# Page tasks moved within the latent attention, and another opening of the front stage

**Trace summary.** One profiled execution on the slowest core, in us unless ns is written; L12 is line 12 of the kernel. 1 busy time (PEld: TensorE's weight loads), 2 busy tenths in 40 slices (PEclk: granted clock), 3 DMA queues, 4 the chain that ended last, 5 costly groups with the idle time before them and its releaser, 6 DMA issues. The chain is left out here.

```text
span 781.1 us, 12978 instructions; the slowest of 8 cores (763.5 to 781.1 us)
## 1 busy us (share of the span) xinstructions
PE 700.2 (90%) x4778; PEld 628.5 (80%) x4778; DVE 407.8 (52%) x932; ACT 344.6 (44%) x764; POOL 184.3 (24%) x197
## 2 busy tenths in 40 slices
PE   0889999999999999999999977999999799585896
PEld 0789999889999998988999945788888589445882
DVE  1667666332233323555545456688888453524634
ACT  2577676443423223444434345565465355103422
POOL 0101112110000101111111235656555343001340
PEclk9989999999999999999999989999999799698999
DMA  7755654468626262496443233011112400158611
GB/s 198 189 155 147 183 138 111 111 138 197 199 73 170 67 188 68 111 219 172 119 116 99 68 104 113 1 54 30 55 56 67 150 28 2 47 149 238 204 44 55
DMA packets 70806, 90.44 MB, mean 116 GB/s; under 512 B 9786, under 2 KB 55730, under 8 KB 70438
## 3 DMA queue, kind: packets, MB, share of 16 engines
q1 hardware_dynamic: 63656, 57.11, 27.5%
q0 software_dynamic: 6000, 30.80, 14.0%
q10 hardware_dynamic: 1088, 1.70, 0.9%
HBM read 84.31 MB, written 16.30 MB: 129 GB/s over the span
## 5 line engine op out<-in xcount | busy, mean ns | idle before, releaser
L107 PE MATMUL dil_J<-early_xT_hi,early_xd_hi 128*128 128x260 f32 (+5 forms) x480 | 160.2, 334 | 0.9 <-PEq L231 0.9
L108 PE MATMUL dil_J<-early_xT_lo,early_xd_hi 128*128 128x260 f32 (+5 forms) x480 | 149.3, 311 | 0.0
L109 PE MATMUL dil_J<-early_xT_hi,early_xd_lo 128*128 128x260 f32 (+5 forms) x480 | 149.3, 311 | 0.0
L107 PEld LDWEIGHTS dil_J<-early_xT_hi,early_xd_hi 128*128 128x128 f32 x480 | 90.4, 188 | 4.7 <-issue 1.1
L108 PEld LDWEIGHTS dil_J<-early_xT_lo,early_xd_hi 128*128 128x128 f32 x480 | 90.5, 189 | 3.5
L109 PEld LDWEIGHTS dil_J<-early_xT_hi,early_xd_lo 128*128 128x128 f32 x480 | 90.3, 188 | 1.9
L1463 POOL TENSOR_TENSOR mla_p_lo<-mla_p,mla_p_hi 128x512 fp32r<-128x512 f32 (+1 forms) x64 | 71.5, 1126 | 67.2 <-ACT mla_p_hi L1566 65.1
L107 PE MATMUL front_gp<-early_xT_hi,front_w 128*128 128x260 f32 x192 | 56.8, 296 | 2.2 <-ACT all_gates L385 2.2
L768 POOL DMA_DIRECT2D scr_oa<-dil_rec x22 | 14.0, 642 | 181.8 <-DVE dil_rec L1021 181.8
L131 POOL DMA_DIRECT2D all_raw<-in_w_in x26 | 23.2, 894 | 139.4 <-DVE front_w L493 113.3
L109 PE MATMUL front_gp<-early_xT_hi,front_w 128*128 128x260 f32 x192 | 55.0, 286 | 0.0
(11 more groups left out here) (319 smaller groups left out, 1836.9 us busy)
## 6 DMA issues: line engine op xcount, KB each, us to landing
all_raw<-in_w_in POOLq DMA_DIRECT2D x26, 512.0 KB, 5.1
dil_raw<-in_w_in SPq DMA_DIRECT2D x18, 512.0 KB, 5.2
front_xin<-in_x SPq DMA_DIRECT2D x16, 512.0 KB, 6.4
all_raw<-in_w_in SPq DMA_DIRECT2D x16, 512.0 KB, 4.8
out_oraw<-in_w_out SPq DMA_DIRECT2D x8, 512.0 KB, 4.7
out_win_sample<-in_state_win POOLq DMA_DIRECT2D x2, 1984.0 KB, 14.1
mla_window<-scr_hs SPq DMA_DIRECT2D x12, 256.0 KB
mla_window<-in_state_win SPq DMA_DIRECT2D x9, 256.0 KB
```

Source lines behind the costliest of these rows:

```text
L107: pe.matmul(out, w[0], x[0], start=first, stop=False)
L108: pe.matmul(out, w[0], x[1], start=False, stop=False)
L109: return pe.matmul(out, w[1], x[0], start=False, stop=last)
```

**Starting point.**

| what | us |
|---|---|
| median of 3 runs | 784.18 |
| lowest and highest run | 782.54, 788.27 |
| the profiled execution, its own time | 782.89 |
| the profiled execution, span of the slowest core | 781.1 |
| spans of the 8 cores | 763.5 to 781.1 |
| TensorE matmuls busy in the span | 700.2 (90%) |
| VectorE, ScalarE, GpSimd busy | 407.8, 344.6, 184.3 |

**Computes.**

```
xn = rms_norm(x, g_pre)
qa, ka, va, za, cq, ckv, kpe, zb, ma, mb = split(xn @ w_in)
A  = dilated sliding-window attention of qa, ka, va
B  = latent attention of cq, ckv, kpe        # the sample group also attends to the paged cache:
     ckv_past = cache_ckv[page_table];  kpe_past = cache_kpe[page_table]
     s_past   = q_lat . ckv_past + q_pe . kpe_past
m  = sigmoid(ma) * ((A * silu(za)) @ w_proj_a) + sigmoid(mb) * ((B * silu(zb)) @ w_proj_b)
y  = x + rms_norm(m @ w_out, g_post)
```

**Modification.** The page tasks (turning the gathered pages and computing their scores) were listed for ticks 56 to 65 of the latent attention, with their preparation 10, 9 and 1 ticks ahead of the first; they are now listed for ticks 51 to 60. In the front, one row of g_pre is loaded in place of the broadcast; TensorE spreads it over the partitions with two matmuls against a row of ones, and ScalarE copies the result out, ahead of the first tile's squares. The loads of the second and the third token tile wait until the second and the fourth part of the weights have landed. The first tile's high and low parts are made between the two halves of the weight split and ahead of the second tile's squares. The first projection is listed one slot earlier and turns the second tile halfway through. Three matmuls whose result nobody reads are added ahead of it.

```diff
--- before.py
+++ after.py
@@ -161,7 +161,9 @@
 
 
         raw = gates[:, :, :].rearrange("p j n -> p (j n)")[:, 0:KC * LAT].rearrange("p (c n) -> p c n", c=KC)
+        grow = gates[:, :, :].rearrange("p j n -> p (j n)")[0:1, KC * LAT:KC * LAT + D + P]
         ident_in, g_in, consts, rest_in = m.sem("ident_in"), m.sem("g_in"), m.sem("consts"), m.sem("rest_in")
+        row_set, g_spread, g_put = m.sem("row_set"), m.sem("g_spread"), m.sem("g_put")
         x_in = [m.sem(f"x_in{b}") for b in range(2)]
         w_in = [m.sem(f"w_in{b}") for b in range(KC // 2)]
         gw_in = [m.pool_sem(f"gw_in{b}") for b in range(2)]
@@ -254,9 +256,12 @@
                     sp.dma_start(cs[0:TOK - whole * P, whole, :, :], t["rope_rows"][whole * P:TOK]).then_inc(rest_in, 16)
 
                 load(0)
-                sp.dma_start(g[:, :], t["g_pre"].partition_broadcast(P)).then_inc(g_in, 16)
+                sp.dma_start(grow[:, 0:D], t["g_pre"].rearrange("(o n) -> o n", o=1)).then_inc(g_in, 16)
                 sp.dma_start(ident[:, :], t["ident"]).then_inc(ident_in, 16)
+
+                sp.wait_ge(w_in[1], 16)
                 load(1)
+                sp.wait_ge(w_in[3], 16)
 
                 def store_nat(i):
 
@@ -404,15 +409,14 @@
                         turned_out(i - STORE)
                     for j in gates_in(i - 1, 1):
                         gate_out_of(j)
-                    if i == 2:
-                        for c in range(4, KC):
-                            split_weights(c)
-                        high(0)
-                    if i < TILES:
-                        square(i)
                     if i == 1:
                         for c in range(4):
                             split_weights(c)
+                        high(0)
+                        for c in range(4, KC):
+                            split_weights(c)
+                    if i < TILES:
+                        square(i)
                     if i == GATE_SLOT - 1:
                         gate_high(0)
                         gate_high(1)
@@ -426,12 +430,15 @@
                             first_high()
 
                 load_weights()
+                for half in range(2):
+                    act.wait_ge(g_spread, half + 1)
+                    act.activation(g[:, half * 512:(half + 1) * 512], pj[half][:, :], ACT.Copy).then_inc(g_put, 1)
                 each_slot(body)
 
             @block.vector
             def _(dve):
                 dve.memset(eps[:, :], EPS).then_inc(eps_set, 1)
-                dve.wait_ge(g_in, 16)
+                dve.memset(grow[:, D:D + P], 1.0).then_inc(row_set, 1)
                 half = ROPE // 2
 
                 def norm(i):
@@ -439,6 +446,8 @@
                     dve.wait_ge(rooted, i + 1)
                     dve.reciprocal(stat[b][r, 2:3], stat[b][r, 1:2]).then_inc(inverted, 1)
                     dve.wait_ge(inverted, i + 1)
+                    if i == 0:
+                        dve.wait_ge(g_put, 2)
                     dve.scalar_tensor_tensor(xn[b][r, :], xin[b][r, :], stat[b][r, 2:3], g[r, :], ALU.mult, ALU.mult)\
                         .then_inc(xn_ready, 1)
 
@@ -507,15 +516,14 @@
                     if FULL <= i - STATS < TILES:
                         key_sums(i - STATS)
                     next_gate_low(i - 1, 1)
-                    if i == 2:
-                        for c in range(4, KC):
-                            split_weights(c)
-                        low(0)
-                    if i < TILES:
-                        norm(i)
                     if i == 1:
                         for c in range(4):
                             split_weights(c)
+                        low(0)
+                        for c in range(4, KC):
+                            split_weights(c)
+                    if i < TILES:
+                        norm(i)
                     if i == GATE_SLOT - 1:
                         gate_low(0)
                         gate_low(1)
@@ -530,6 +538,18 @@
 
             @block.tensor
             def _(pe):
+                pe.wait_ge(g_in, 16)
+                pe.wait_ge(row_set, 1)
+                for half in range(2):
+                    pe.matmul(pj[half][:, :], grow[:, D:D + P], grow[:, half * 512:(half + 1) * 512],
+                              start=True, stop=True).then_inc(g_spread, 1)
+
+                def spare(count):
+
+                    for _ in range(count):
+                        pe.matmul(gp[:, :], grow[:, D:D + P], grow[:, 0:512], start=True, stop=True)
+
+                spare(2)
                 pe.wait_ge(ident_in, 16)
 
                 def turn(i):
@@ -548,7 +568,11 @@
                     out, x = pj[i % 2][0:rows_of(i), :], [place(h, i) for h in range(2)]
                     for c in range(KC):
                         if i == 0:
+                            if c == 0:
+                                pe.wait_ge(g_put, 2)
                             pe.wait_ge(w_lo, c + 1)
+                            if c == KC // 2:
+                                turn(1)
                         if full(i):
                             last = split_matmul(pe, out[:, cols], [x[h][:, c, :] for h in range(2)],
                                                 [w[h][:, c, cols] for h in range(2)], c == 0, c == KC - 1)
@@ -579,9 +603,10 @@
                     last.then_inc(gate_ready, 1)
 
                 def body(i):
-                    if i == PROJECT:
+                    if i == TURN_X + 1:
+                        spare(1)
                         project(0)
-                    if 0 <= i - TURN_X < TILES:
+                    elif 0 <= i - TURN_X < TILES:
                         turn(i - TURN_X)
                     if 0 <= i - TURN < TILES:
                         turn_latents(i - TURN)
@@ -1319,7 +1344,7 @@
             SIDE[at + MERGE_TICKS[-1] + 1].append(("turn", tile))
 
         def page_tick(k):
-            return (H - 1) * NU + 12 * k // 10
+            return (H - 2) * NU + 3 + 5 * k // 4
 
         SIDE[page_tick(0) - 10] += [("uk", 0)]
         SIDE[page_tick(0) - 9] += [("uk", 1)]
```

**After the run.** The kernel now needs 4.0% more time.

| what | before | changed |
|---|---|---|
| median, us | 784.37 (6 runs) | 824.1 (6 runs) |
| lowest and highest run, us | 782.54, 791.75 | 810.88, 831.7 |
| ratio to the kernel before, 95% interval | 1 | 1.040 (1.034 to 1.046) |
| span of core 1 in the profiled run, us | 781.1 | 803.4 |
| core 1: start of the dilated stage, us | 167.6 | 166.1 |

The kernel became 4% slower, by about 31 us; the span of core 1 grew by 22.3 us.

The account below looks back on a forecast made before the run. The prediction took TensorE to bound the kernel almost everywhere the change acts, with idle time in the opening. It summed 784.2 - 6 (front) + 2 (page move) = 780 us, range 772 to 787.

Parts of the forecast that it names:

- Where the gain and the loss would lie: Whole kernel: reordering work where TensorE is busy saves nothing; only its idle time counts, in the opening; page tasks don't shrink.
- is bound by TensorE: After the first projection's start: TensorE bounds what follows, so 5 to 7.5 us of the front's gain should reach the end.
- The stall: Ticks 51 to 54: page copies behind two VectorE maxima of 636 ns each stall TensorE 1 to 2 us in three or four ticks.
- about 2 us lost: Latent attention's page ticks: net loss of about 2 us, from stalls in ticks 51 to 54 less what late ticks give back.
- The time that the late ticks were to give back: Late ticks, now without page work: limited by the exponentials, they return only part of the stalls' time.
- strongest case for slower, at 790 us: Late spread row leaves the front 2 us gain; copies stall TensorE 6 us or more and lower its clock: 790 us.
- I take 6: Front: 6 us gained, from 5 to 7.5 us expected to reach the end through an earlier first projection.
- 15.5 to 17.5 us forecast: Front: forecast start of the first projection, which started at 24.89 us before.
- about 8 to 9.5 us: Front: forecast time for the spread row of g_pre to be in place.

**Why the prediction was wrong.**

The prediction was 780 us, no change beyond 1%; the kernel became 4% slower.

The main cause: the page tasks (small matmuls whose results ScalarE and VectorE copy out, each one half) now stand in the ticks that also hold the maxima of the last head, and VectorE takes the maxima ahead of the copies of the pages, which TensorE needs at once in the next tick. On core 1 TensorE waited four times for these copies, 1.77 to 2.67 us each, and behind them its granted clock was at half for most of the time: 0.52 from 640 to 645 us, 0.51 from 655 to 660 us, 0.50 from 660 to 675 us. With the page tasks moved and nothing else changed the kernel took 1.041 times as long as before; with the whole change and VectorE's copies put ahead of its maxima it took 1.000 times.

- *Where the gain and the loss would lie* (only idle time of TensorE counts; the page tasks gain nothing by moving): right. The move brought nothing even with VectorE's copies put first. But that what follows the first projection "is bound by TensorE" was wrong, as the point on the front shows.
- *The stall* (1 to 2 us in three or four of the ticks 51 to 54, for copies behind two maxima): right in its mechanism, a little short in its size; four waits, 8.3 us in all. One more wait was overlooked: the latent queries now stand right behind the queries of the last head, 2.1 us. It is no part of the loss of 4%, as the kernel with the copies first keeps it and takes 1.000 times as long as before; whether it costs a few microseconds was not tried by itself.
- *The price of the page move, "about 2 us lost"*: this is the step that failed. The page ticks and the rest of the latent attention took 25.5 us more on core 1 (77.40 against 51.90 us), 9.1 us of it idle and 16.4 us longer matmuls, at a granted clock of 0.70 in place of 0.93. The time that the late ticks were to give back does not show in that sum. The prediction named the clock only as part of its strongest case for slower, at 790 us, and there too it was priced at a few microseconds. The trace of before had a row to price it by: from 615 to 625 us, behind a wait of 5.4 us for GpSimd, the granted clock is 0.50 to 0.53 (rows below). A wait of 2 us in each of several ticks in a row was to be priced with the matmuls that follow it at half speed, not by itself.
- *The front, "I take 6"*: a term mis-sized. The first projection did start 5.85 us earlier, later than the 15.5 to 17.5 us forecast, as the spread row was in place only at 11.7 us: two spreading matmuls that began at 7.29 us and ran for 3.78 us, where the forecast had about 8 to 9.5 us. But the gain was gone by the second projection, which started at 32.86 us against 32.69 us before. The second tile's normalisation had been moved behind the weights and the first tile's parts (21.10 us, where it began at 18.41 us before), its buffer came free later, the fourth tile landed later, and its squares stand ahead of the second tile's high part in ScalarE's list; TensorE waited 3.60 us. Behind that wait its granted clock was 0.67 from 32 to 40 us, where it was 1.00 before, and the third projection started 2.2 us later than before. This chain is read from the trace and was not tried in a run. So the front was not bound by TensorE behind its opening; in the trace of before, too, TensorE was busy only 17.42 of the 20 us from 40 to 60 us, at a clock of 0.83. With the front alone changed the kernel took 0.997 times as long as before (0.994 to 1.0005): at most a small gain.

The two rows of the kernel before by which the clock could have been priced, busy time by stretch on core 1 (the granted clock stands third from the end):

```profile
615.00:620.00 5.00, 4.30 (x14) 2.50 (x15) 2.13 (x5) 1.94 (x4) 3.72 (x5) 0.53 0.31 105
620.00:625.00 5.00, 5.00 (x22) 4.61 (x21) 2.77 (x6) 1.70 (x3) 1.89 (x2) 0.50 0.00 2
```

The Trainium skill, page "TensorE: Matmul & The Clock Gate", section "HAM oscillation — how this bites in real kernels", describes a kernel whose TensorE waits about 3 to 5 us for a DMA between bursts of matmuls, so that every burst starts at the low clock and pays for the change each time. The waits here were shorter, 1.77 to 2.67 us, and the traces show the same effect: over the stretch with these waits the matmuls took 16.4 us longer on core 1, and six matmuls that nobody reads, put into the waits, won back about 17 us of the slowest core's time.

The same page, section "Architectural detail: the array is 16× 32×32, not 1× 128×128", says that ScalarE and VectorE work off their queues strictly in order. The trace agrees: VectorE sat idle ahead of a maximum until 635.50 us, while two copies behind it had had their data since 633.52 us.

**What to carry to other kernels.**

Where several engines work off lists of tasks tick by tick, moving a task to another tick also moves it behind the neighbours it has there, on every engine: look at which task's input comes last in the tick, and put what the next tick needs first ahead of it. Price a wait of the engine that bounds the kernel together with the clock of what follows it, above all when it comes back in every tick. And a start that is earlier is a gain only if the next thing in the chain, here the fourth token tile, comes earlier too.

**What the runs showed of the hardware.**

Short waits that came back were followed by the lower level of the clock. In the changed kernel TensorE ran at the upper level (2.4 GHz, 1.00; a matmul of 256 columns took 0.28 us) until 635.6 us, waited 1.92 us, and three microseconds later ran at the lower one (1.2 GHz, 0.50; 0.41 us). With four waits of 1.77 to 2.67 us and one of 2.1 us the mean clock was 0.70 from 620 to 697 us. With the copies put first, and only one wait of 0.7 us left among the same matmuls, it stayed at 1.00 from 634 to 662 us.

More surprising was the way back: 8.1 us of matmuls without any use, put into a stretch that TensorE bounds, took about 17 us off the time of the slowest core. They did not hold the clock alike on all cores of one execution: in the page ticks it was 0.90 and 0.92 on cores 2 and 3, and 0.80 and 0.77 on cores 0 and 1. On core 1, behind waits of 0.5 and 1.3 us that ended at 648.25 and 650.67 us, the clock was at 0.50 from 660 to 670 us.
